# First RMSNorm of a two-layer diffusion backbone: half of the squares on VectorE, and squares issued one chunk ahead

## What was changed

In ScalarE's program the squares of a chunk cover tiles 0 to 3 alone, and those of the next chunk are issued between the exponential and the shifts of the present chunk. VectorE computes the squares of tiles 4 to 7 as products of a tile with itself: those of chunk 0 before the first norm's loop, those of chunk c + 1 ahead of the products of chunk c. TensorE's sum waits for both halves.

```diff
@@ tensor_program
         for c, (t0, n, _) in enumerate(CHUNKS):
             e.wait_ge(*a_norm.at('sq', 0, c))
+            e.wait_ge(*v_norm.at('sq', c))
             take(c % 4, a_norm, 'ln', 0, c)
@@ vector_program
         scales(0, A1, 'n1g', 1)
 
+        def squares(c):
+            t0, n, _ = CHUNKS[c]
+            e.wait_ge(*v_load.at('x', (t0 + n) // 128 - 1, 1))
+            for k in range(4, 8):
+                inst = tt(STREAM[0][:, k, t0:t0 + n], XL[:, k, t0:t0 + n], XL[:, k, t0:t0 + n], ALU.mult)
+            inst.then_inc(*v_norm.up('sq', c))
+
+        squares(0)
         e.wait_ge(*v_ada.at('n1gs', 0))
         for c, (t0, n, s_) in enumerate(CHUNKS):
+            if c < 4:
+                squares(c + 1)
             e.wait_ge(*a_norm.at('rs', 0, c))
@@ scalar_program
-        for c, (t0, n, s_) in enumerate(CHUNKS):
+        def squares1(c):
+            t0, n, _ = CHUNKS[c]
             e.wait_ge(*v_load.at('x', (t0 + n) // 128 - 1, 1))
-            for k in range(8):
+            for k in range(4):
                 inst = act(STREAM[0][:, k, t0:t0 + n], XL[:, k, t0:t0 + n], AF.Square)
             inst.then_inc(*a_norm.up('sq', 0, c))
+
+        squares1(0)
+        for c, (t0, n, s_) in enumerate(CHUNKS):
             e.wait_ge(*pe_norm.at(0, c))
...
             act(rs, rs, AF.Exp, scale=-0.5).then_inc(*a_norm.up('rs', 0, c))
+            if c < 4:
+                squares1(c + 1)
             for k in range(8):
```

## The computation

```python
def rmsnorm(x, g):
    xf = x.astype(jnp.float32)
    y = xf * lax.rsqrt(jnp.mean(xf * xf, axis=-1, keepdims=True) + EPS)
    return (y * g).astype(x.dtype)

def modulate(h, shift, scale):
    return h * (1.0 + scale) + shift

x = x + grid_pos_embed(ROWS)                    # (8, 2048, 1024); ctx: (8, 256, 1024)
...
for l in range(2):
    mod_lat = (silu(c) @ ada_w[l] + ada_b[l])   # adaLN: 6 x 1024 values, context likewise
    ...
    h_ctx = modulate(rmsnorm(xc, norm1_g[l]), csh1, csc1)
    h_lat = modulate(rmsnorm(x, norm1_g[l]), sh1, sc1)
    # h @ w_in[l] -> RG-LRU, gated linear attention, mLSTM -> w_out[l] -> MLP
```

## Where the time went without the edit

| | |
|---|---|
| median of 3 runs | 2597.93 us (2597.0 to 2604.41) |
| the profiled execution: its time, its span | 2606.2 us, 2604.7 us (core 1; the cores 2579.4 to 2604.7 us) |
| PE busy | 2074.1 us, 80% |
| PEld busy | 1186.4 us, 46% |
| DVE busy | 1148.1 us, 44% |
| ACT busy | 1049.7 us, 40% |
| POOL busy | 381.6 us, 15% |
| granted TensorE clock, core 1 | 0.881 of full speed |
| chain that ended last, whole span | PE 68%, DVE 10%, issue 7%, ACT 7%, DMA 5%, POOL 2% |

### Profiler output for the unedited kernel

How to read it: one execution, slowest core, us unless ns; L and a number is a source line. 1 busy time by engine, 2 the same in 40 slices (tenths; PEclk the granted TensorE clock), 3 DMA queues, 4 the chain that set the end, 5 groups by cost and what they waited for, 6 DMA issues and landing times.

```text
span 2604.7 us, 42817 instructions; the slowest of 8 cores (2579.4 to 2604.7 us)
## 1 busy us (share of the span) xinstructions
PE 2074.1 (80%) x14718; PEld 1186.4 (46%) x14718; DVE 1148.1 (44%) x1914; ACT 1049.7 (40%) x2034; POOL 381.6 (15%) x443
## 2 busy tenths in 40 slices
PE   4467348998864899999998816898886599999996
PEld 3132124564432566666654303465443256665543
DVE  5252665644462432432421476564455342352342
ACT  1253677744322422522521577674332331241231
POOL 0123411223220000000001241122322000000000
PEclk8679669999867899999999857899895799999998
DMA  8999466564114122432454209544410422233252
GB/s 204 226 119 132 62 71 76 62 69 48 22 17 146 69 94 81 146 130 81 146 119 94 21 1 95 76 59 50 50 18 17 153 98 82 82 130 131 102 189 81
DMA packets 173728, 237.44 MB, mean 91 GB/s; under 512 B 66192, under 2 KB 141008, under 8 KB 161232
## 3 DMA queue, kind: packets, MB, share of 16 engines
q0 software_dynamic: 141968, 87.25, 26.7%
q1 hardware_dynamic: 22192, 120.19, 13.6%
q10 hardware_dynamic: 9360, 27.26, 3.0%
HBM read 285.76 MB, written 60.82 MB: 133 GB/s over the span
## 4 chain that ended last, share of the span: by engine, by line
PE 68%; DVE 10%; issue 7%; ACT 7%; DMA 5%; POOL 2%; DVEq 1%; ACTq 0%; POOLq 0%; SPq 0%
PE psum L436 43%; PE psum L851 18%; DMA XT<-xs 2%; ACT BUF L1328 2%; DMA AW<-ada_w 2%; DVE IM L879 1%; PE psum L672 1%; DVE GSC L868 1%; ACT GRS L1328 1%; PE psum L706 1%; DMA ST<-x 1%; DVE IM L868 1%; DVE GPL L879 1%; DVE GZ L876 1%; DVE GKD L868 1%
## 5 line engine op out<-in xcount | busy, mean ns | idle before, releaser
L436 PE MATMUL psum<-H,RING 128*128 128x384 bf16 (+2 forms) x2816 | 481.5, 334 | 21.8 <-ACT H L1328 21.8
L436 PEld LDWEIGHTS psum<-H,RING 128*128 128x128 bf16 x2816 | 277.2, 99 | 221.5 <-issue 30.3
L851 PE MATMUL psum<-A1Y,RING 128*128 128x384 bf16 (+2 forms) x2112 | 359.3, 331 | 6.2 <-DVE XT L876 6.2
L876 DVE SCALAR_TENSOR_TENSOR XT<-psum,MOD,XT 128x384 f32<-128x384 f32 (+2 forms) x176 | 103.7, 625 | 509.1 <-PE psum L851 403.7
L1328 ACT ACTIVATE TM<-psum 128x384 f32<-128x384 f32 (+2 forms) x352 | 175.7, 500 | 300.2 <-PE psum L436 156.0
L851 PEld LDWEIGHTS psum<-A1Y,RING 128*128 128x128 bf16 x2112 | 206.2, 98 | 156.7 <-issue 11.5
L868 DVE TENSOR_TENSOR A1Y<-TM 128x384 bf16<-128x384 f32 (+2 forms) x264 | 149.6, 570 | 191.6 <-ACT TM L1328 190.8
L868 DVE TENSOR_TENSOR GSC<-psum,CB 128x1024 bf16<-128x1024 f32 x108 | 131.9, 1221 | 205.6 <-PE psum L652 122.4
L1328 ACT ACTIVATE H<-XT 128x384 bf16<-128x384 f32 (+2 forms) x88 | 42.4, 525 | 303.6 <-DVE XT L876 303.6
L436 PE MATMUL psum<-BUF,WO 128*128 128x384 bf16 (+2 forms) x704 | 128.6, 347 | 39.7 <-DVE XT L876 33.2
L851 PE MATMUL psum<-A1X,RING 128*128 128x384 bf16 (+2 forms) x704 | 121.7, 331 | 0.0
(11 more groups left out here) (218 smaller groups left out, 3302.2 us busy)
## 6 DMA issues: line engine op xcount, KB each, us to landing
RING<-w1s SPq DMA_DIRECT2D x48, 1024.0 KB, 5.0
RING<-w2s SPq DMA_DIRECT2D x48, 1024.0 KB, 5.0
AW<-ada_w POOLq DMA_DIRECT2D x24, 1024.0 KB, 16.5
w1s<-mlp_w POOLq DMA_DIRECT2D x16, 1024.0 KB, 51.3
w2s<-mlp_w POOLq DMA_DIRECT2D x16, 1024.0 KB, 14.2
XT<-xs ACTq DMA_DIRECT2D x5, 3072.0 KB, 25.9
xs<-XT ACTq DMA_DIRECT2D x3, 3072.0 KB, 11.8
ST<-x SPq DMA_DIRECT2D x16, 512.0 KB, 5.9
```

What stands on the lines that cost most here:

```text
L436: inst = e.matmul(out, lhsT=lhsT, rhs=rhs, start=(i == 0), stop=(i == len(pairs) - 1))
L851: inst = e.matmul(ps(b * 512, n), lhsT=v3(RING[i % NR], 256)[:, f % 16, kt * 128:(kt + 1) * 128], rhs=a1t(l, f, t0 - p0, n), start=(f == 0 ...
L876: return e.scalar_tensor_tensor(out=out, in0=in0, scalar=sc, in1=in1, op0=op0, op1=op1)
```

## A guess before measuring

ScalarE was taken to set the norm's pace between about 100 and 170 us, with a late adaLN weight transfer limiting the gain: 12 us saved, less 2 us for a fuller DMA queue, net 10 us, giving 2588 us, range 2581 to 2597.

## On the chip

New time over old: 0.9972, so close to no change.

The kernel with the change takes 2595.64 us, against 2601.53 us for the kernel before (medians of 20 runs each). The ratio is 0.9972 with a 95% interval of 0.9965 to 0.998, about 7.3 us less (5.2 to 9.1 us, by 2601.53 times one minus the ratio). The ratio leaves out executions in which a whole die ran at a lower clock; the medians do not. Timed again in a later session, the same change gave a ratio of 0.9966 (0.9953 to 0.9979).

A forecast was written before the change was run, and what follows sets the result against it.

The forecast's parts named there:

- The round of 9.3 us: Norm, per big chunk: factor 1.4, four squares 2.1, shifts 5.4 and 0.3 us, with the sum running under the shifts.
- The 26 us: Norm: saving over four big chunks, 6.6 us each, if the engines alone set the pace.
- The gate: Between two sums on TensorE: an adaLN product waits for its DMA until 134.54, so the fourth sum starts at 138.1, not 143.01.
- 12 us, and what follows moves up with it: End of the norm: last shifts end near 158.5 instead of 170.5 us, and later stages start earlier with them.
- 2 us off for a fuller DMA queue in the RG-LRU stage: Start of the RG-LRU stage: the DMA queue is fuller by then, costing 2 us of the gain.
- The way to the other side: Transfers saturate to about 190 us, gained time becomes waits for later adaLN weights, late first chunk adds a little: 2602 us.

The follow-up runs named there:

- the look-ahead alone: Against the kernel before: ScalarE keeps all eight squares but makes the next chunk's between exponential and shifts; ratio 0.9994 (0.998 to 1.0007).
- the split alone: Against the kernel before: ScalarE and VectorE each make four squares of a chunk, just before waiting for that chunk's factor; ratio 1.0 (0.9972 to 1.0028).
- both loads moved: Whole change plus adaLN loads 6 to 8 issued ahead of the RG-LRU weights, and head-group weights (`WB`) behind adaLN loads 12 to 15; ratio 0.9998 (0.9988 to 1.0008).

## Afterwards

### Why the prediction was right

The forecast was 10 us less (2588 from 2598 us), in a range of 2581 to 2597 us. Measured were 7.3 us less (5.2 to 9.1) by the ratio, with a median of 2595.64 us, near the upper end of the range: 3 us of that are the smaller gain, and 4 us are the kernel before, whose median was 2601.53 us over 20 runs and not 2598. The direction, the place and the mechanism were right; the size was 3 us too large. The main cause of the measured gain is that the stage behind the norm starts 8.3 and 7.8 us earlier in two executions of the change: the fourth sum no longer waits for ScalarE's shifts of the chunk before, but only for an adaLN product whose weights land at 134 us.

Below, the adaLN products are counted from 0; the one between the third and the fourth sum of squares is product 6. "From product 3" means: counted on each core from VectorE's copy of that product's result, which lies ahead of all that the change touches.

- **What bounds the stretch.** The forecast said that ScalarE's serial round of factor, shifts and next squares, 15.9 us for a chunk, sets the pace, and that by the engines alone a chunk would need 9.3 us, which saves 26 us over four chunks. The round of 9.3 us was there: from the fourth sum to the fifth it took 8.4 us in a kernel with three adaLN products moved out of the norm, and 8.3 us passed between the last two factors with the change itself. The 26 us were seen in no kernel that kept the adaLN products in the norm.
- **The gate, the main cause of the measured size.** The forecast said that product 6 waits for weights that land at 134.5 us, so that the fourth sum starts at 138.1 us and only 12 us can be had. Measured: the transfer took 37.8 us and released product 6 at 134.26 us after 14.27 us of idle TensorE; the fourth sum started at 138.28 us. With nothing altered but the order of the loads, so that product 6 started at 122.54 us, the fourth sum started at 124.86 us. So in the norm the change saves what it can ahead of and behind this one transfer, and no more.
- **12 us, and what follows moves up with it: the term that was too large.** The last shifts were forecast at 158.5 us and ended at 156.6 us. But 2.1 to 2.4 us of such differences are chance, as this execution's transfers were earlier already ahead of the change (product 3 started at 92.19 us and not at 94.33). Counted from product 3, the last shifts ended after 70.5 us in the kernel before (median of the cores), and after 60.6 and 61.3 us in two executions of the change: 9.9 and 9.2 us less, not 12. The forecast had read the slowest core, on which they ended after 72.4 us. And the next stage does not follow the last shifts. Its first projection starts when TensorE has done product 8, which waits for VectorE's copy of product 7 behind the fourth chunk's products (2.11 us of idle TensorE ahead of product 8). Counted in the same way, that start moved from 65.0 to 56.8 and 57.2 us, so **the 12 us measured 8.3 and 7.8 us**. (On the slowest core of each execution the start moved from 165.20 to 152.74 us.)
- **2 us off for a fuller DMA queue in the RG-LRU stage.** With the change no such loss is seen: to product 23, near 320 us, the gain is 9.0 us in one execution and 7.3 us in the other. So the term that was too large and the 2 us taken off for nothing partly cancelled, which is luck. The idea was right one step further on. Kernels that came 12 to 14 us ahead by product 11 (adaLN products moved out of the norm, or their loads put forward) waited 5.8 to 11.8 us for later adaLN weights, had 1.0 to 3.1 us left at product 23, and measured ratios of 0.9994, 1.0 and 0.9998. None of them kept as much as the change.
- **The two halves.** The prediction did not part them. Counted from product 3, the look-ahead alone brought the projection 7.2 us forward and the split alone did not bring it forward (65.3 us, and 65.0 before). The split alone measured a ratio of 1.0 (0.9972 to 1.0028). Yet the look-ahead alone measured only 0.9994 (0.998 to 1.0007). All cores of its profiled execution ran from about 200 us on at a granted clock of 0.81, which the change's cores did not have, and it lost 3.8 us of its lead between products 11 and 23, as much as that clock costs other cores there (they took 122.0 to 126.9 us, and 118.0 to 122.7 us without it). Over its timed executions the mean granted clock was 0.883, and 0.885 for the kernel before, so they probably lost it in the same way. This is not shown, nor is it ruled out that the split is worth more later than the trace shows.
- **The way to the other side.** The forecast named that the transfers saturate to about 190 us, and that gained time turns into waits for later adaLN weights, for 2602 us. That did not happen to the change, but something close to it happened to the three kernels that went further: their waits came between 155 and 260 us, and their total was that of the kernel before.

What stays open: the ratios give 7.3 us and 8.9 us (0.0034 times 2607.53) in the two timings, the stretch from product 3 to 23 gives 9.0 and 7.3 us. The later stages last 1 to 3 us longer on some cores than on others in every kernel, and single executions don't tell which of these microseconds is whose. The kernels with one half, with the products moved and with loads put forward were timed on a chip on which the change itself was not, so that their ratios beside the change's rest on the kernel before alone. Why some kernels get the clock of 0.81 more often is open too.

### What to carry to other kernels

Before costing a faster stage by its engines, list what else stands in the order of the engine that ends it: a product for another purpose that waits for its own DMA is a gate which no faster neighbour opens. Issuing independent work of the next chunk ahead of the dependent work of this one gained more in the norm (7.2 us at the next stage) than moving half of it to an idle engine (nothing), and moved work helps only if its place in the other engine's order is early too. When a gate is a transfer in a full phase, putting it forward gains nothing in the end if the later transfers of the same phase are the real limit: measure at a mark behind the phase, not in it. Count from a mark ahead of the change, on every core: here one core's positions made 12 us of what was 8.

### What the runs showed of the hardware that was not expected

From about 201 to 213 us on (166 us on one pair with the loads put forward), in pieces up to 369 us, some cores ran neither at the full clock nor at half of it, but at a granted clock of 0.81. It was always both cores of a neighbouring pair (such as 2 and 3, or 6 and 7), while other pairs had none of it. It was so on one pair with the kernel before, on none with the change in both executions, on two pairs with the split alone, on all four with the look-ahead alone, on none with the adaLN products behind the projection, on three with the loads put forward, on none with both loads moved. Here are eight products of 128x512 on core 6 of the kernel before, from its timeline:

```profile
228.46 2.26 PE L436 MATMUL psum<-AW,CCb 128*2 128x512 bf16 x8
```

and the same with the change on core 3, from its timeline:

```profile
217.78 1.89 PE L436 MATMUL psum<-AW,CCb 128*2 128x512 bf16 x8 [0.77 <-DVE MOD L869]
```

1.89 / 2.26 is 0.84. As the kernel before has it too, it isn't made by the change. The table of windows of the kernel before puts the mean granted clock of 214 to 238 us at 0.81 on core 6 and at 1.00 on core 5 of the same die:

```profile
214.00:238.00 24.00, 19.36 (x83) 7.59 (x82) 9.10 (x15) 3.62 (x7) 4.22 (x6) 0.81 0.68 99
```

```profile
214.00:238.00 24.00, 17.85 (x89) 7.29 (x86) 9.95 (x17) 6.69 (x12) 5.47 (x8) 1.00 0.78 114
```

Columns: busy time and instructions of PE, PEld, DVE, ACT and POOL, then granted clock, DMA share and GB/s. Between 191 and 353 us the two slowed cores of the kernel before took 168.2 and 163.1 us, the other six 159.0 to 161.4 us. The Trainium skill, "TensorE: Matmul & The Clock Gate", section "Seeing it yourself", tells of a limit that takes a whole die to 13/16 of the clock. 13/16 is the 0.81 seen here; that a whole die goes together is not what these traces show, where single pairs had it. What starts it was not tried.
